# Output rows scaled half rows behind their sums, and FFN transposes moved inside the last attention steps

### What does this kernel compute?

```python
def rmsnorm(x, g):
    xf = x.astype(jnp.float32)
    y = xf * lax.rsqrt(jnp.mean(xf * xf, axis=-1, keepdims=True) + RMS_EPS)
    return (y * g.astype(jnp.float32)).astype(x.dtype)
...
def swiglu(hn, w_gate_up, w_down):
    gu = hn @ w_gate_up
    g, u = jnp.split(gu, 2, axis=-1)
    return (jax.nn.silu(g) * u) @ w_down
...
        h = h + jnp.concatenate([conv_out, gm_out], axis=-1) @ w_out
        h = h + cross_attention(rmsnorm(h, norm_xa_g), mn, xa_wq, xa_wkv, xa_wo)
        h = h + swiglu(rmsnorm(h, norm_ffn_g), ffn_w_gate_up, ffn_w_down)
    return rmsnorm(h, final_norm_g)
```

### Which lines change?

Three things are changed. The scaling of output rows on VectorE is moved behind later half rows (`rows_out`), with four buffers in place of two, Ln and Exp for two blocks at a time outside the last step, and the last block's statistics and scaling by halves. The five chunks of the last step are placed behind half rows 1, 2, 4, 5 and 6 of the step before it, where they were behind 0 to 4. The transposes of FFN blocks 1 to 3 are put ahead of `output` of the last three attention blocks, with their scaling and copies moved to suit.

```diff
+def following(i, r):
+    if i + 1 == len(STEPS):
+        return None
+    if i + 2 == len(STEPS):
+        return {1: 0, 2: 1, 4: 2, 5: 3, 6: 4}.get(r)
+    return r if r < FFN_GROUPS[STEPS[i + 1][0]][1] else None
...
-    k.yb = [tile("yb%d" % j, R6 + 10 * KB + 4 * KB * j, [128, D], F32) for j in range(2)]
+    k.yb = [tile("yb%d" % j, R4 + 4 * KB * j, [128, D], F32) for j in range(4)]
...
# SyncE: four buffers; the last block is stored in two halves
+    g = NSUB - 1
+    for hf in range(2):
+        sp.wait_ge(k.yo.sem, k.yo.count(g, hf))
+        sp.dma_start(out=k.out_d[g * 128:(g + 1) * 128, hf * 512:(hf + 1) * 512],
+                     in_=k.yb[g % 4][:, hf * 512:(hf + 1) * 512]).then_inc(k.st_last, 16)
...
# TensorE, attention
+        if g > NSUB - 4:
+            A3(k.rt, g - (NSUB - 4))
         output(g)
-        if g >= NSUB - 4:
-            A3(k.rt, g - (NSUB - 4))
+        if g == NSUB - 4:
+            A3(k.rt, 0)
...
# ScalarE, attention
+        if g > NSUB - 4:
+            transposed(k.rt, g - (NSUB - 4))
         squares_out(g)
-        if g >= NSUB - 4:
-            transposed(k.rt, g - (NSUB - 4))
+        if g == NSUB - 4:
+            transposed(k.rt, 0)
...
# ScalarE, last group
+    def last_row_stats():
+        g = NSUB - 1
+        out(k.r2, "DN", len(STEPS) - 1, 3, 0)
...
+        i = act.activation(out=k.junk3[:, 0:512], in_=k.h[:, g, 0:512], func=AF.Square, accum_out=k.stath[:, 0:1])
...
+        i = act.activation(out=k.stath[:, 1:2], in_=k.stath[:, 0:1], func=AF.Copy, scale=1.0 / D, bias=RMS_EPS)
+        i.then_inc(k.half.sem, k.half.hit())
+        out(k.r2, "DN", len(STEPS) - 1, 3, 1)
+        i = act.activation(out=k.junk3[:, 512:1024], in_=k.h[:, g, 512:1024], func=AF.Square,
+                           accum_out=k.stat_t[:, 3, g:g + 1])
...
+        i = act.activation(out=k.lnr_t[:, 3, g:g + 1], in_=k.stat_t[:, 3, g:g + 1], func=AF.Ln, scale=1.0 / D,
+                           bias=k.stath[:, 1:2])
...
             if gi == 3 and r in (2, 4, 6):
-                last_stats(4 * t + r // 2 - 1)
-            if i + 1 < len(STEPS) and r < FFN_GROUPS[STEPS[i + 1][0]][1]:
-                gate(i + 1, r)
-            if gi == 0 and t + 2 < NT2 and r < 4:
-                transposed(k.r2, 4 * (t + 2) + r)
-        if gi == 3:
+                g = 4 * t + r // 2 - 1
+                last_stats(g)
+                if t + 1 == NT2:
+                    finish(3, g, g + 1)
+                elif r == 4:
+                    finish(3, g - 1, g + 1)
+            c = following(i, r)
+            if c is not None:
+                gate(i + 1, c)
...
+        if gi == 3 and t + 1 < NT2:
             last_stats(4 * t + 3)
+            finish(3, 4 * t + 2, 4 * t + 4)
+    last_row_stats()
...
# VectorE, attention
-        else:
-            scaled3(g + 4 - NSUB)
+        elif g + 4 == NSUB:
+            scaled3(0)
...
         for hf in range(2):
             accumulate(k.ro, ("O", g, hf), g, hf)
+        if NSUB > g + 1 >= NSUB - 3:
+            scaled3(g + 5 - NSUB)
...
# VectorE, last group
+        last = i + 1 == len(STEPS)
         for r in range(8):
-            if gi == 3 and r in (2, 4, 6):
-                rows_out(4 * t + r // 2 - 1)
+            if gi == 3 and t > 0 and r in (1, 2):
+                rows_out(4 * t - 3 + r)
+            if last and r in (4, 6):
+                rows_out(4 * t + r // 2 - 2)
             accumulate(k.r2, ("DN", i, r // 2, r % 2), 4 * t + r // 2, r % 2)
-            if i + 1 < len(STEPS) and r < FFN_GROUPS[STEPS[i + 1][0]][1]:
-                hidden(i + 1, r)
-        if gi == 3:
-            rows_out(4 * t + 3)
+            c = following(i, r)
+            if c is not None:
+                hidden(i + 1, c)
+            if gi == 3 and not last and r >= 6:
+                rows_out(4 * t + r - 6)
+    rows_out(NSUB - 2)
+    last_row_out()
```

More of the change, by code:

```diff
@@ L141, in declare @@
     k.ld_wd = [load("wd%d" % i) for i in range(4)]
-    k.st_out = [nc.alloc_semaphore("st_out%d" % i) for i in range(2)]
+    k.st_out = [nc.alloc_semaphore("st_out%d" % i) for i in range(4)]
+    k.st_last = nc.alloc_semaphore("st_last")
     def flag(name):
@@ L161, in declare @@
     k.yo = flag("output_rows")
+    k.half = flag("half_mean_square")
     halves = [nc.alloc_psum_tensor("ps%s" % n, [128, 2048], F32) for n in "AB"]
@@ L313, in sync_program @@
     sp.dma_start(out=k.gbf[:], in_=k.g_fin_d.partition_broadcast(128)).then_inc(k.ld_gbf, 16)
-    for g in range(NSUB):
+    for g in range(NSUB - 1):
         sp.wait_ge(k.yo.sem, k.yo.count(g))
-        sp.dma_start(out=k.out_d[g * 128:(g + 1) * 128, :], in_=k.yb[g % 2][:]).then_inc(k.st_out[g % 2], 16)
-    for j in range(2):
-        sp.wait_ge(k.st_out[j], 16 * NSUB // 2)
+        sp.dma_start(out=k.out_d[g * 128:(g + 1) * 128, :], in_=k.yb[g % 4][:]).then_inc(k.st_out[g % 4], 16)
+    g = NSUB - 1
[3 more added lines that the diff above has]
+                     in_=k.yb[g % 4][:, hf * 512:(hf + 1) * 512]).then_inc(k.st_last, 16)
+    for j in range(4):
+        sp.wait_ge(k.st_out[j], 16 * (NSUB // 4 - (j == 3)))
+    sp.wait_ge(k.st_last, 32)
 def load_group(pool, k, gi):
@@ L749, in pe_program @@
         bi = gi % 2
-        more = i + 1 < len(STEPS)
         if t == 0:
@@ L759, in pe_program @@
                                       for c in range(G)])
-                c = 2 * s + hf
-                if more and c < FFN_GROUPS[STEPS[i + 1][0]][1]:
+                c = following(i, 2 * s + hf)
+                if c is not None:
                     if c == 0 and STEPS[i + 1][1] == 0:
@@ L768, in pe_program @@
                     gate_up(i + 1, c)
-                if gi == 0 and t + 2 < NT2 and c < 4:
+                if gi == 0 and t + 2 < NT2 and c is not None and c < 4:
                     A3(k.r2, 4 * (t + 2) + c)
@@ L1054, in last_stats @@
         squares(3, g, k.junk3)
-        finish(3, g, g + 1)
+    def last_row_stats():
+        g = NSUB - 1
+        out(k.r2, "DN", len(STEPS) - 1, 3, 0)
+        act.wait_ge(k.stat.sem, k.stat.n)
+        i = act.activation(out=k.junk3[:, 0:512], in_=k.h[:, g, 0:512], func=AF.Square, accum_out=k.stath[:, 0:1])
+        i.then_inc(k.stat.sem, k.stat.hit("first_half"))
+        act.wait_ge(k.stat.sem, k.stat.count("first_half"))
+        i = act.activation(out=k.stath[:, 1:2], in_=k.stath[:, 0:1], func=AF.Copy, scale=1.0 / D, bias=RMS_EPS)
[3 more added lines that the diff above has]
+                           accum_out=k.stat_t[:, 3, g:g + 1])
+        i.then_inc(k.stat.sem, k.stat.hit(3, g))
+        act.wait_ge(k.half.sem, k.half.count())
+        act.wait_ge(k.stat.sem, k.stat.count(3, g))
+        i = act.activation(out=k.lnr_t[:, 3, g:g + 1], in_=k.stat_t[:, 3, g:g + 1], func=AF.Ln, scale=1.0 / D,
+                           bias=k.stath[:, 1:2])
+        i.then_inc(k.lnr.sem, k.lnr.hit(3, g + 1))
+        act.wait_ge(k.lnr.sem, k.lnr.count(3, g + 1))
+        i = act.activation(out=k.rstd_t[:, 3, g:g + 1], in_=k.lnr_t[:, 3, g:g + 1], func=AF.Exp, scale=-0.5)
+        i.then_inc(k.rstd.sem, k.rstd.hit(3, g + 1))
     for c in range(6):
@@ L1063, in act_program @@
             if gi == 3 and r in (2, 4, 6):
-                last_stats(4 * t + r // 2 - 1)
-            if i + 1 < len(STEPS) and r < FFN_GROUPS[STEPS[i + 1][0]][1]:
-                gate(i + 1, r)
-            if gi == 0 and t + 2 < NT2 and r < 4:
-                transposed(k.r2, 4 * (t + 2) + r)
-        if gi == 3:
+                g = 4 * t + r // 2 - 1
[7 more added lines that the diff above has]
+                gate(i + 1, c)
+                if gi == 0 and t + 2 < NT2 and c < 4:
+                    transposed(k.r2, 4 * (t + 2) + c)
+        if gi == 3 and t + 1 < NT2:
             last_stats(4 * t + 3)
+            finish(3, 4 * t + 2, 4 * t + 4)
+    last_row_stats()
 def dve_program(dve, k):
@@ L1461, in rows_out, with last_row_out @@
     def rows_out(g):
[L1462 to L1465, removed]
+        dve.wait_ge(k.rstd.sem, k.rstd.count(3, g + 1 if g >= NSUB - 4 else g // 2 * 2 + 2))
+        if g >= 4:
+            dve.wait_ge(k.st_out[g % 4], 16 * (g // 4))
+        i = dve.scalar_tensor_tensor(out=k.yb[g % 4][:], in0=k.h[:, g, :], scalar=k.rstd_t[:, 3, g:g + 1], in1=k.gbf[:],
                                      op0=ALU.mult, op1=ALU.mult)
         i.then_inc(k.yo.sem, k.yo.hit(g))
+    def last_row_out():
+        g = NSUB - 1
+        dve.wait_ge(k.rstd.sem, k.rstd.count(3, g + 1))
+        dve.wait_ge(k.st_out[g % 4], 16 * (g // 4))
+        for hf in range(2):
+            half = slice(hf * 512, (hf + 1) * 512)
+            i = dve.scalar_tensor_tensor(out=k.yb[g % 4][:, half], in0=k.h[:, g, half], scalar=k.rstd_t[:, 3, g:g + 1],
+                                         in1=k.gbf[:, half], op0=ALU.mult, op1=ALU.mult)
+            i.then_inc(k.yo.sem, k.yo.hit(g, hf))
     for g in range(4, 8):
```

### What did one profiled run look like?

How to read it: one execution, slowest core, us unless ns; L and a number is a source line. 1 busy time by engine, 2 the same in 40 slices (tenths; PEclk the granted TensorE clock), 3 DMA queues, 4 the chain that set the end, 5 groups by cost and what they waited for, 6 DMA issues and landing times.

```text
span 929.9 us, 13515 instructions; the slowest of 8 cores (921.2 to 929.9 us)
## 1 busy us (share of the span) xinstructions
PE 850.5 (91%) x4640; PEld 424.6 (46%) x4640; DVE 465.6 (50%) x711; ACT 324.9 (35%) x605; POOL 81.3 (9%) x72
## 2 busy tenths in 40 slices
PE   1878999969988899998899999999999999999990
PEld 1334694434447355554444444444444444444440
DVE  2458466778675577776344232323233333334544
ACT  2653135656763434444421211111111111125662
POOL 3036003326010000000000000100000000000000
PEclk9979959979999999999999999999999999999996
DMA  9862622005999200000930000190000900001122
GB/s 174 204 219 31 106 40 53 1 1 85 189 179 164 65 1 1 1 24 1 142 63 1 1 1 1 20 151 1 1 0 1 162 8 1 1 22 69 73 87 113
DMA packets 28465, 57.15 MB, mean 61 GB/s; under 512 B 1360, under 2 KB 13648, under 8 KB 28144
## 3 DMA queue, kind: packets, MB, share of 16 engines
q0 software_dynamic: 22032, 34.11, 23.8%
q1 hardware_dynamic: 6368, 22.17, 7.1%
HBM read 82.01 MB, written 8.39 MB: 97 GB/s over the span
## 4 chain that ended last, share of the span: by engine, by line
PE 79%; DVE 6%; DMA 5%; ACT 5%; issue 4%; POOL 1%; DVEq 0%; SPq 0%; ACTq 0%; POOLq 0%
PE psB L442 37%; PE psA L442 34%; DMA sb_w_glu<-w_in 3%; PE psB L451 2%; DMA sb_h<-x 2%; ACT sb_junk L791 1%; DVE sb_h L1310 1%; PE psA L655 1%; PE psB L553 1%; PE psA L553 1%; PE psB L554 1%; PE psA L554 1%; PE psB L655 1%; DVE sb_t L1299 1%; DVE sb_hs L1095 1%
## 5 line engine op out<-in xcount | busy, mean ns | idle before, releaser
L1310 DVE TENSOR_TENSOR sb_h<-psB,sb_h 128x512 f32<-128x512 f32 x111 | 75.6, 689 | 57.9 <-PE psB L442 57.8
L791 ACT ACTIVATE sb_junk<-sb_h 128x1024 bf16<-128x1024 f32 x64 | 67.6, 1056 | 74.4 <-DVE sb_h L1310 60.0
L442 PE MATMUL psA<-sb_hnT,sb_wg 128*128 128x512 bf16 x352 | 83.8, 381 | 3.4 <-ACT sb_hnT L1024 3.4
L442 PE MATMUL psA<-sb_wd,sb_hmid 128*128 128x512 bf16 x357 | 85.4, 379 | 1.1 <-DVE sb_hmid L1459 1.1
L1459 DVE TENSOR_TENSOR sb_hmid<-psB,sb_sg 128x512 bf16<-128x512 f32 x44 | 30.4, 691 | 107.6 <-PE psB L442 104.8
L442 PE MATMUL psA<-sb_hnT,sb_wu 128*128 128x512 bf16 x352 | 84.2, 383 | 0.0
L1459 DVE TENSOR_TENSOR sb_hmid<-psA,sb_sg 128x512 bf16<-128x512 f32 x44 | 30.4, 691 | 106.6 <-PE psA L442 105.5
L442 PE MATMUL psB<-sb_hnT,sb_wg 128*128 128x512 bf16 x352 | 83.2, 379 | 0.0
L442 PE MATMUL psB<-sb_hnT,sb_wu 128*128 128x512 bf16 x352 | 83.1, 379 | 0.0
L442 PE MATMUL psB<-sb_wd,sb_hmid 128*128 128x512 bf16 x347 | 82.7, 379 | 0.0
L1048 ACT ACTIVATE sb_sg<-psA 128x512 f32<-128x512 f32 x44 | 26.3, 598 | 158.4 <-PE psA L442 158.4
(11 more groups left out here) (167 smaller groups left out, 1124.1 us busy)
## 6 DMA issues: line engine op xcount, KB each, us to landing
sb_h<-x SPq DMA_DIRECT2D x16, 512.0 KB, 11.7
out<-sb_yb SPq DMA_DIRECT2D x16, 512.0 KB, 2.6
sb_wg<-ffn_w_gate_up POOLq DMA_DIRECT2D x2, 1536.0 KB, 16.1
sb_wu<-ffn_w_gate_up POOLq DMA_DIRECT2D x2, 1536.0 KB, 25.1
sb_wd<-ffn_w_down POOLq DMA_DIRECT2D x2, 1536.0 KB, 31.6
sb_wg<-ffn_w_gate_up POOLq DMA_DIRECT2D x2, 1280.0 KB, 13.0
sb_wu<-ffn_w_gate_up POOLq DMA_DIRECT2D x2, 1280.0 KB, 19.4
sb_wd<-ffn_w_down POOLq DMA_DIRECT2D x2, 1280.0 KB, 24.7
```

The costliest lines, as they stand in the source:

```text
L442: i = pe.matmul(out, lhsT=l, rhs=r, start=(j == 0), stop=(j == m - 1))
L791: i = act.activation(out=junk[:], in_=k.h[:, g, :], func=AF.Square, accum_out=k.stat_t[:, si, g:g + 1])
L1310: i = dve.tensor_tensor(out=k.h[:, g, hf * 512:(hf + 1) * 512], in0=b.f32(), in1=k.h[:, g, hf * 512:(hf + 1) * 512], op=ALU.add)
```

### What were the times without the change?

| | value |
|---|---|
| time, median of 3 | 930.78 us (929.52 to 931.88) |
| the profiled execution's own time | 930.98 us |
| its span (slowest core; all cores 921.2 to 929.9) | 929.9 us |
| TensorE matmul busy | 850.5 us, 91% |
| VectorE busy | 465.6 us, 50% |
| ScalarE busy | 324.9 us, 35% |
| share of TensorE in the chain that ended last | 79% |
| mean granted TensorE clock, by core | 0.959 to 0.963 |

### What did the forecast say?

TensorE was taken to set the pace up to the last down products, then VectorE and ScalarE in turns. Savings of 8.4 (tail and last store), 2.2 (join) and 0.6 (clock) made about 11.2 us: 919.6 us, range 916.6 to 923.0.

### What happened to the run time?

Faster: a run takes 1.3% less time than it did.

| | before | after |
|---|---|---|
| time, median | 930.78 us (929.52 to 931.88, 3 runs) | 919.34 us (918.30 to 920.15, 4 runs) |
| ratio, 95% interval | | 0.9871 (0.9858 to 0.9885) |
| profiled span, slowest core | 929.9 us (core 7) | 919.1 us (core 3) |
| spans of the cores | 921.2 to 929.9 us | 909.7 to 919.1 us |
| table loads on ScalarE for Ln / for Silu | 13 / 9 | 10 / 6 |

The kernel became 1.29% faster by the ratio, about 12 us, and 11.4 us by the medians. The forecast was 919.6 us.

What follows compares the result with a forecast made beforehand.

Steps and rivals of the forecast that it cites:

- The tail: End of the kernel: counting VectorE's queued work, the last scaling ends at 918.0 us instead of 926.16, 8.1 us less.
- The last hidden tile: Last input of the down products: ready at about 899.7 us, counted back from the last matmul's end at 908.80.
- The table load in the wait for blocks 10 and 11: Near the end: one wait of 1.5 us, its statistics taking squares of 1.06, a load of 1.28, Ln and Exp.
- The last store: After the last scaling: the store is half-sized, which saves 0.3 us.
- The join: Attention to FFN: a 3.41 us stall and 0.61 of transposes go, outputs of blocks 14 and 15 wait longer; net 2.2 less.
- The new wait for the scaling ahead of the last two outputs: Attention blocks 14 and 15: output waits for a scaling of 1.28 us, some 0.9 us more each than 1.05.
- The clock behind the stall: Matmuls behind the attention-to-FFN gap: a shorter gap may give back 0.5 to 1.7 us; half counted, 0.6.
- The way to slower: Stalls near 1.8 us before outputs 14 and 15 drop TensorE's clock, last hidden tile late: 934 us; slower 0.01.

### Why was the prediction right?

The main cause of the gain is the lag between the sums of a block and its scaling; the three scalings of the last step alone account for 6.5 to 6.7 us of it. Before, from the last hidden tile on (the last input of the down products, which VectorE makes), VectorE met each block's scaling straight behind its sums and stood for squares, Ln and Exp: six waits, 13.7 us in all, four of them ending after TensorE had finished. With the scalings some half rows later VectorE does other sums and scalings meanwhile, and waits 2.3 us. The tail, from the last matmul to the end of the last scaling, fell from 17.34 to 8.60 us, which is 8.7 of the 12 us. With only the scalings of blocks 12 to 14 put back behind their sums, and all else of the change kept, the tail was 15.05 us and the kernel 0.52% faster than before, where the whole change makes it 1.29% faster. With only those three scalings moved in the old kernel, the tail was 10.65 us. With all lags, four buffers and paired Ln and Exp, but attention, chunks and last block as of old, it was 8.62 us and the kernel 0.97% faster.

- **The tail, forecast to end 8.1 us earlier by a count of VectorE's work from the last hidden tile.** Right, a little low. The count was seven scalings, nine sums and two scaled halves (15.5 us), 1.5 us of wait for the statistics of block 10, and 1.3 us for the last block's. The trace has 1.55 us and 0.84 us for the two waits, so the second was put 0.46 too high. The last hidden tile, forecast 9.1 us ahead of the last matmul's end, is ready 9.05 us ahead of it (898.57 and 907.62 us), and the last scaling ends at 916.21 us. Measured from the last matmul, 8.74 us were gained. The forecast's own working for that tile, 45 matmuls of 0.225 us back from 908.80 and 0.69 on, gives 899.4 us and not the 899.7 it states; that the stated one fits is luck, worth 0.3 us.
- **The table load in the wait for blocks 10 and 11.** Right: it begins at 901.74 us and lasts 1.28, and Ln follows at 903.03. The Trainium skill, "ScalarE: Activation LUTs", section "What ACT_TABLE_LOAD costs", states some 1.28 us for the load and some 1.38 us more of drain for a switch. The trace agrees with the first number; of the second it shows nothing here, since the load starts 0.07 us behind the read of the accumulated squares and Ln 0.01 us behind the load. By the page's sum the wait would have been an estimated 2.9 us and not 1.55.
- **The last store, forecast 0.3 us shorter.** Low. With the last block whole, the end of the span lay 3.53 us (median of cores) behind the last scaling, and with halves 3.06: 0.5 us. Against that the halves cost 0.11 us ahead of it. Net 0.4.
- **The join, forecast 2.2 us shorter.** Nearly right: 1.77 us on each of eight cores. The new wait for the scaling ahead of the last two outputs was put at 0.9 us more than the 1.05 us of before. VectorE's copy of the weights, which the output waits for, started 0.89 us behind the start of the last sum; with a scaling of 1.28 us between them it starts 1.80 us behind it. The last two outputs start 6.46 us apart (435.00 to 441.46), where they were 5.56 apart (431.51 to 437.07), so 0.90 more for each, as forecast. The FFN transposes of 0.61 us lie inside this wait and cost nothing more. What the forecast overlooked is the attention block before those: the transposes of block 1 also moved ahead of an output, with no idle time there to hide them, and it grew by 0.45 us. Gone are the stall of 3.41 us and the 0.61 of transposes ahead of it; 0.90, 0.90 and 0.45 came instead.
- **The clock behind the stall, forecast as 0.6 us, half of what it may give.** The size on one core is 1.65 to 1.69 us, and which cores pay differs from kernel to kernel; nothing here says why. In the four kernels with the old join (3.41 us stall), each profiled once on eight cores, the matmuls behind it ran partly at 1.2 GHz on 17 of 32 cores. In the four with the new one the clock fell on 2 of 32 cores. With the attention part alone put back the kernel took 924.14 us; by the ratios that costs 3.2 us, near the 1.77 and the 1.68 of a slowest core that paid. The Trainium skill, "TensorE: Matmul & The Clock Gate", section "Part 1: The HAM clock gate", says that a throttled clock is the resting state and activity is what lifts it; where the clock fell, the granted clock here is in line with it, 0.72 on average in a stretch of 6 us behind the 3.41 us stall and 1.00 in the 6 us of work after those. On 15 of 32 cores the same stall brought no fall.
- **The way to slower, stalls near 1.8 us that drop the clock for long and a late last hidden tile.** The stalls came at 1.80 us. On two cores of 32 the clock did fall there, for 1.7 us of loss each (on the one looked at, a product took 5.30 us against 3.61); nowhere for long. The last hidden tile does hold TensorE up, by 0.14 us over the old place of the chunks (458.81 against 458.67 us), and the shorter tail gives that back: with the chunks put back where they were, the sum of the two stretches moved by 0.01 us. Spreading them does nothing.

That the forecast of 919.6 us met the measured 919.34 so closely is in part luck: the tail and the last store were put too low by 0.6 and 0.1 to 0.2 us, the join too high by 0.4, and the clock's 0.6 was half of a gain that comes on some cores and not on others. The parts do not sum to the medians' difference to the tenth: 8.74 for the tail, 0.4 to 0.5 for the last store, 1.77 for the join and minus 0.14 for the chunks are 10.8 us, and a slowest core that escapes the clock's fall adds up to 1.7. The measured 12 us (11 to 13 by the interval) lie between. Of the tail's gain, 2.03 us came only when blocks 8 to 11 were lagged too, with Ln and Exp taken in pairs and four buffers. How much of it belongs to each was not tried separately; with two buffers and the lag in the last step alone no scaling waited for a store, which speaks against the buffers.

### What carries over to other kernels?

When a result needs a reduction on one engine before another can finish it, put the finishing step some tiles behind in the finishing engine's program. An engine that runs its program in order stands still through each such hand-over; here that was 2.06 us for every block, and it shows as soon as the matmuls that hid it have ended. Count a tail as the work of its busiest engine from the moment when the last matmul-bound input arrives, and include every block still queued in front of it: for the kernel with only the last step's three scalings moved, a count that left out the two blocks in front gave a tail of 6 to 7 us, and 10.65 was measured. Splitting the last tile shortened only its store here, by 0.5 us. It did not bring its statistics sooner, since the first half's extra steps on ScalarE held up the second half; that was so even where ScalarE had been idle before (a wait of 2.04 us with halves, 2.06 without).

### What did the runs show of the hardware?

- A stall of TensorE does not cost its clock every time. The same 3.41 us, at the same point of the same program, was followed by matmuls at half rate on 17 cores of 32. A fall cost 1.65 to 1.69 us whichever stall brought it, and a stall of 1.80 us could bring it too (2 cores of 32).
- The stretches of eight cores that share a chip agreed within 0.05 us over 458 us, although each core began them at its own time, up to 11 us apart. Apart from the clock's fall and the last store, what differs between cores here is decided before the last attention blocks.
